# Recurrence of a hybrid transformer layer on 8 cores: another order of the four engines' work, substitution as single steps, one mask on GpSimd

## What was changed

It reorders the parts in the loops of TensorE, ScalarE and VectorE, and cuts some parts up so that they can be placed singly:

- the eight picks are single parts (`pick`), seven ahead of the first `turn` and one behind it with `identity`; all 21 instructions of the substitution are single parts, counted by one semaphore `block_step`, and lie between other instructions;
- `operands` is cut in five (`reading`, `rates`, `removal`, `key_scale`, `written`), placed at five points;
- the mask of `kept` goes from VectorE to GpSimd, as two affine selects of 64 partitions, behind the copy of `v_st`;
- TensorE issues `scores` ahead of `rhs`, `turns` ahead of the second `solve`, `ends` of the second half ahead of the second level's `xt_ps` product, and `from_keys` for c = 0 ahead of the third `level_w`; ScalarE copies `raw` ahead of `p` and makes the exponentials ahead of the second `u`, the key factors ahead of `tok`.

The diff, cut to its core:

```diff
         def from_values(self, v):
-            pe.wait_ge(kept_done, v + 1)
-            pe.wait_ge(turn_done, 2 * v + 2)
+            pe.wait_ge(kept_done, 2 * v + 2)
+            pe.wait_ge(turn_done, 2 * v + 1)
...
-        def keys(self, v):
-            dve = self.eng
-            wait(dve, p_mm, 2 * (v - 2))
-            dve.wait_ge(raw_done, v + 1)
-            self.link(nc.vector.copy_predicated(kept[v % 3][:], keep.m_strict[:].rearrange("p (e u) t -> p e u t", e=2), raw[v % 2][:, :, 1]))
-            dve.sem_inc(kept_done, 1)
...
+        def substitute(self, v, steps):
+            dve, x = self.eng, x_block[v % 2]
+            for n in steps:
+                j = BLOCK - 2 - n // 3
+                right = slice(j + 1, BLOCK)
+                dve.wait_ge(block_step, SUB * v + PICKS + 1 + n)
...
         def _(act):
+                if blocked:
+                    t.scores(v + 1)
                 if solved:
                     t.rhs(v - 1, 0)
-                if blocked:
-                    t.scores(v + 1)
...
                 if here:
                     t.x(v, 1)
+                if made:
+                    t.exps(v + 2)
                 if solved:
                     t.solve(v - 1, 1)
                 if made:
-                    t.exps(v + 2)
+                    t.key_factors(v + 2)
                 if blocked:
                     t.turns(v + 1, 0)
-                if made:
-                    t.key_factors(v + 2)
...
                 nc.gpsimd.tensor_copy(v_st[:], seg(rk, slice(T_V, T_V + PAIRS), v)).then_inc(v_done, 1)
+                pool.wait_ge(v_done, v + 1)
+                wait(pool, p_mm, 2 * (v - 2))
+                pool.wait_ge(raw_done, v + 1)
+                for x in range(2):
+                    nc.gpsimd.affine_select(out=kept[v % 3][rows(x)],
+                                            in_=raw[v % 2][rows(x), :, 1], compare_op=ALU.is_ge, fill=0.0,
+                                            base=-1, pattern=[[0, 2], [0, PAIRS], [1, NEAR]], channel_multiplier=-1).then_inc(kept_done, 1)
+                    pool.wait_ge(kept_done, 2 * v + x + 1)
```

More of the change, by code:

```diff
@@ L932, in operands, with rates, removal @@
+        def rates(self, v):
+            dve = self.eng
+            dve.wait_ge(exp_done, v + 1)
+            dve.wait_ge(th_done, v + 1)
+            wait(dve, bk_done, v)
+            nc.vector.scalar_tensor_tensor(a_e[:], th[:, 1], 1.0, inv[:], ALU.add, ALU.mult).then_inc(rate_done, 1)
+        def removal(self, v):
+            dve = self.eng
+            dve.wait_ge(rate_done, v + 1)
             wait(dve, turn_mm, 2 * (v - 1))
             wait(dve, out_mm, v - 1 - EMIT)
-            dve.wait_ge(th_done, v + 1)
@@ new lines, in identity @@
+        def identity(self, v):
+            dve = self.eng
+            dve.wait_ge(block_step, SUB * v + PICKS)
+            wait(dve, x1t_done, v - 1)
+            nc.vector.tensor_tensor(x_block[v % 2][:], block[:], keep.block_ident[:], ALU.add).then_inc(block_step, 1)
+        def substitute(self, v, steps):
[4 more added lines that the diff above has]
+                dve.wait_ge(block_step, SUB * v + PICKS + 1 + n)
+                if n % 3 == 0:
+                    row_j = [i - i % BLOCK + j for i in range(32)]
+                    nc.vector.stream_shuffle(row[:, :, right], x[:, :, right], row_j).then_inc(block_step, 1)
+                elif n % 3 == 1:
+                    nc.vector.tensor_tensor(row[:, :, right], row[:, :, right],
+                                            block[:, :, j:j + 1].broadcast_to([P, HEADS, BLOCK - 1 - j]), ALU.mult).then_inc(block_step, 1)
+                else:
+                    nc.vector.tensor_tensor(x[:, :, right], x[:, :, right], row[:, :, right], ALU.add).then_inc(block_step, 1)
@@ L1159, in _ @@
                 if blocked:
-                    t.blocks(v + 1)
-                    t.keys(v + 1)
+                    t.pick(v + 1, range(0, 7))
                 if here:
@@ L1172, in _ @@
                 if blocked:
[L1173 removed]
+                    t.substitute(v + 1, range(3, 7))
                 if here:
```

115 lines of the change are left out of this document (66 added, 49 removed).

## What the kernel has to compute

```python
def step(S, inp):
    r_t, w_t, k_t, v_t, kk_t, a_t = inp
    s_kk = jnp.einsum('bhvk,bhk->bhv', S, kk_t)
    S = S * w_t[:, :, None, :] - s_kk[..., None] * (kk_t * a_t)[:, :, None, :] + v_t[..., None] * k_t[:, :, None, :]
    y = jnp.einsum('bhvk,bhk->bhv', S, r_t) if emit else None
    return S, y
```

## Where the time went without the edit

| what | us |
|---|---|
| median of 3 runs | 898.56 (898.14 to 944.98) |
| the profiled execution as a whole | 896.64 |
| its span, first to last instruction, slowest core | 894.9 |
| spans of the eight cores | 884.8 to 894.9 |
| PE, DVE, ACT, POOL busy over the span | 738.5, 431.2, 308.6, 105.9 |
| recurrence, first `raw` to the last output copy | 302.76 to 648.61 |

### Its profile

One profiled execution on the slowest core, in us unless ns is written; L12 is line 12 of the kernel. 1 busy time (PEld: TensorE's weight loads), 2 busy tenths in 40 slices (PEclk: granted clock), 3 DMA queues, 4 the chain that ended last, 5 costly groups with the idle time before them and its releaser, 6 DMA issues. The chain is left out here.

```text
span 894.9 us, 19991 instructions; the slowest of 8 cores (884.8 to 894.9 us)
## 1 busy us (share of the span) xinstructions
PE 738.5 (83%) x8580; PEld 556.5 (62%) x8580; DVE 431.2 (48%) x992; ACT 308.6 (34%) x668; POOL 105.9 (12%) x205
## 2 busy tenths in 40 slices
PE   5967999999995877767777777657798989979996
PEld 1345877888884266666666666656654446769942
DVE  1388268730112547767677766764247004333222
ACT  3354122200200456556455566532232224530001
POOL 8523212121202000000000001000030400000000
PEclk9969999999997979999999999978979999999999
DMA  9920101001214500000000003000066845007750
GB/s 267 334 87 24 48 23 48 24 24 48 67 63 147 167 23 3 3 3 3 2 4 2 3 3 120 2 3 2 3 240 186 299 122 208 1 1 249 269 212 24
DMA packets 16892, 75.14 MB, mean 84 GB/s; under 512 B 1826, under 2 KB 2082, under 8 KB 14500
## 3 DMA queue, kind: packets, MB, share of 16 engines
q1 hardware_dynamic: 16372, 71.90, 23.9%
q10 hardware_dynamic: 432, 1.97, 0.6%
HBM read 71.37 MB, written 2.49 MB: 83 GB/s over the span
## 5 line engine op out<-in xcount | busy, mean ns | idle before, releaser
L393 PE MATMUL in_ps<-h_hi,in_hi 128*128 128x512 f32 (+1 forms) x312 | 80.6, 367 | 9.0 <-ACT h_hi L523 9.0
L393 PE MATMUL in_ps<-h_lo,in_hi 128*128 128x512 f32 (+1 forms) x312 | 79.4, 363 | 3.1 <-DVE h_lo L426 1.4
L393 PE MATMUL in_ps<-h_hi,in_lo 128*128 128x512 f32 (+1 forms) x312 | 78.9, 362 | 0.0
L705 PE MATMUL w_ps<-xm,raw 64*64 64x64 f32 x1248 | 48.0, 230 | 34.1 <-DVE xm L996 33.8
L705 PEld LDWEIGHTS w_ps<-xm,raw 64*64 64x64 f32 x1248 | 42.4, 143 | 40.8 <-DVE xm L996 40.8
L393 PEld LDWEIGHTS in_ps<-h_hi,in_hi 128*128 128x128 f32 x312 | 53.1, 192 | 19.6 <-ACT h_hi L523 10.3
L393 PEld LDWEIGHTS in_ps<-h_lo,in_hi 128*128 128x128 f32 x312 | 52.4, 190 | 14.3 <-DVE h_lo L426 3.2
L393 PEld LDWEIGHTS in_ps<-h_hi,in_lo 128*128 128x128 f32 x312 | 52.5, 190 | 10.0 <-POOL in_lo L476 0.5
L695 PE MATMUL xt_ps<-xt,wp 64*64 64x64 f32 x832 | 30.0, 222 | 25.5 <-DVE wp L986 25.4
L476 POOL TENSOR_TENSOR in_lo<-in_raw,in_hi 128x1024 fp32r<-128x1024 f32 x13 | 32.1, 2466 | 154.7 <-ACT in_hi L496 154.7
L950 DVE COPY_PREDICATED block<-m_block,raw 128x64 f32<-128x64 uint8 x104 | 24.3, 234 | 46.6 <-ACT raw L862 43.4
(11 more groups left out here) (285 smaller groups left out, 1420.5 us busy)
## 6 DMA issues: line engine op xcount, KB each, us to landing
rk<-w_in_dram SPq DMA_DIRECT2D x22, 512.0 KB, 6.0
wm<-wm_dram SPq DMA_DIRECT2D x8, 1024.0 KB, 19.3
in_raw<-w_in_dram SPq DMA_DIRECT2D x16, 512.0 KB, 3.6
rk<-w_merge_dram SPq DMA_DIRECT2D x3, 2048.0 KB, 7.7
gate_raw<-w_merge_dram SPq DMA_DIRECT2D x3, 2048.0 KB, 11.5
br_w<-w_merge_dram SPq DMA_DIRECT2D x6, 1024.0 KB, 14.3
x_in<-x_dram SPq DMA_DIRECT2D x10, 512.0 KB, 22.6
po_w<-w_out_dram SPq DMA_DIRECT2D x1, 4096.0 KB, 15.5
```

The source lines that it names most:

```text
L393: last = nc.tensor.matmul(out_ps[:, b, a:e], w[:, b, k * P:(k + 1) * P], h[:, k, a:e], start=k == 0 and w is w_hi and h is hi, stop=k == K ...
L705: last = nc.tensor.matmul(w_ps[rows(x), h, :], raw[v % 2][rows(x), h // PAIRS, 0, h % PAIRS, :], xm[rows(x), h, :], start=True, stop=True)
```

## A guess before measuring

Bound: a chain of hand-overs between four part-full engines, 23.04 us per step (24.66 with a swap). Gain 59.7 + 2.1 - 2.7 - 4.4 = 54.7 off 896.64 gives 841.9, plus 1.9: 844 us; range 832 to 866.

## Measured

The kernel now needs 7.0% less time.

The changed kernel takes 837.13 us, median of 4 runs (830.75 to 846.33), for 898.35 of the kernel before on the same chip: ratio 0.930, 95% interval 0.920 to 0.940. A second timing, in five rounds, gave 830.34 us and 0.923 (0.920 to 0.926). The profiled execution took 833.26 us with a span of 831.5, so 63.4 of span are gone, where the prediction's sum had 54.7.

What follows compares the result with a forecast made beforehand.

Steps and rivals of the forecast that it cites:

- (a): Up to transpose 1: kept-key mask leaves VectorE, saving 0.72 us and a 0.22 wait; transpose ready at about 2.27.
- (b): GpSimd's two selections, 0.66 us each, hold two of VectorE's picks; 0.8 lost, first transpose at 2.73.
- (c): Transpose 1 to mask 3: TensorE's queue sets 4.86 anyway, mask at 5.0; contention costs 0.14 us per step.
- (d): Mask 3 to transpose 2: five small substitution steps beside the scan instead of three; 2.75 us, transpose at 7.75.
- (e): Transpose 2 to mask 4: one operand comes in, fewer substitution steps; 2.35 us for 2.40, mask at 10.1.
- (f): Mask 4 to transpose 3: TensorE's earlier `ends` removes VectorE's 2.24 us idle; 2.7 us, transpose at 12.8.
- (g): Transpose 3 to mask 5: two operands left there instead of five; 2.1 us for 3.85, mask at 14.9.
- (h): Mask 5 to end of `raw`: scores ahead of rhs, 3.95 us for 4.41; period 18.85, with swap 19.25.
- A: Rival: GpSimd's selections slow, 2 us each, or holding more than picks; 2.7 us per period lost, 874 us; chance 0.12.
- B: Rival: selections over 2.9 us each cancel the gain; kernel slower, 914 us at 3.8 each; chance 0.04.
- C: Rival: reordering only moves waits because TensorE's queue is late; period 22 to 23, taken as 887 us; chance 0.08.
- D: Rival: picks are not held and the clock stays at its upper level; 8.6 us better, 835 us; chance 0.06.

## Looking back

### Why the prediction was right, and where it was not

Marks in us after T, the end of `raw`; measured in a period with a swap ahead of it (T = 419.88) and in one without (T = 401.54). Both have a swap at their end; the period from 383.21, which has none there, differs from the second by at most 0.03 at every mark:

| mark | before | predicted | swap ahead | none ahead |
|---|---|---|---|---|
| transpose 1 (a, b) | 3.28 | 2.73 | 2.63 | 2.59 |
| mask 3 (c) | 5.36 | 5.0 | 4.95 | 4.77 |
| transpose 2 (d) | 8.02 | 7.75 | 7.56 | 7.39 |
| mask 4 (e) | 10.42 | 10.1 | 9.98 | 9.81 |
| transpose 3 (f) | 14.79 | 12.8 | 12.58 | 12.41 |
| mask 5 (g) | 18.64 | 14.9 | 14.55 | 14.37 |
| next `raw` ends (h) | 23.04 | 18.85, swap 19.25 | 18.68 | 18.34 |

- **(a), (b) right.** A selection takes 657 ns for 660, and seven picks 2.65 to 2.67 instead of 1.86. The picks are held beside GpSimd's selections, which read: up to 697 ns, none over 242 beside memsets. By the rule of the Trainium skill (SBUF — State Buffer, Who interferes with whom) the later of two such instructions waits in full. The trace agrees, now for a predicated copy too: the held picks end 0.07 to 0.09 behind the selections (402.43 for 402.34, 403.15 for 403.08).
- **(c) right, and it is what made the contention harmless.** The prediction gave it 0.14 per step although 0.8 is lost on VectorE, since TensorE's `ends` stands ahead of `w_ps`. It does: `ends` runs 423.12 to 423.80 and `w_ps` starts at 423.64, 3.76 behind T (3.55 predicted), though the transpose is done at 423.22. Taking it away altogether gave 1.0 over twelve periods with memsets and nothing that the timing can tell with the mask back, while doubling it cost 0.7 to 1.0 a step.
- **(f), (g) right**, in place and size: 2.60 from mask 4 to transpose 3 (predicted 2.7), 1.97 from there to mask 5 (2.1 predicted). What the prediction called a floor, 2.08, was 0.11 too high: `w_ps` starts 0.77 behind the transpose (433.23) and takes 1.15, and mask 5 starts 0.05 behind its end.
- **(h) right in mechanism.** 3.97 from mask 5 without a swap ahead (3.95 predicted). The swap's share was mis-sized: 0.4 predicted, and the six periods with a swap at their end are 18.35 to 18.73, where the two without are 18.23 and 18.33. The swap ahead does delay the spread by 0.4 (it starts 0.57 behind T for 0.16, at 420.45 and 401.70), but the picks end as late as it does, so the first transpose moves by 0.04 only. The exchange of scores and rhs alone brings all of the swap's 2.1, as the run with scores first shows.
- **(d), (e) nearly right**: 2.61 from mask 3 to transpose 2 (2.75 predicted) and 2.42 from there to mask 4 (2.35). Up to mask 5 all marks came a little early, by 0.05 to 0.35 with a swap ahead and by 0.14 to 0.53 without, and the step as a whole is 0.5 to 0.6 under the sum.
- **The two losses added at the end, 2.7 for the clock and 4.4 for a queue without slack, were the wrong terms.** Their 7.1 us are the largest error of the sum. In the recurrence neither came: the clock over it is 0.98 where it was 0.93, and all eight middle periods are under their sums. At a step's end, where the clock fell to 0.50 behind 1.39 us of idle time ahead of `rhs` (441.50), TensorE now idles 0.68 (419.45) and 0.47 (437.98) and the step is granted 1.00; that the shorter idle time is the reason is argued, not tested. The 5.4 of which the prediction took half is worked out from no row that it shows. Over their sums were only the first (22.3 for 22.0), the second (19.3 for 18.6) and the first emitting one (20.2 for 19.9); the last was 21.9 for 22.4.
- **The tail gave 4.2 instead of 2.1** (3.4 as a mean over the cores). No run takes it apart.
- **What chance did.** The slowest core of this execution lost 4.4 us behind the recurrence, in a stage that the change does not touch, and started 0.8 later. Both are scatter between cores, by the table of cores above. In the sum for this core the terms not predicted (2.1 in the tail, 4.7 in the periods' sum of 59.7, 7.1 of losses that stayed away) outweigh them: 54.7 + 13.9 - 5.2 = 63.4. Without the scatter the gain would lie further from the forecast's 54.7, near the 66.5 of the mean over the cores: the time fell in the forecast's range with the gain sized too low, mostly by losses that did not come.
- **The signs.** Starts of `raw` are 18.2 to 18.7 apart, under the 18.9 to 19.7 that were named, and alike with and without a swap, as forecast. VectorE's share near 90% is met over the eight middle periods (132.54 of 147.69) and not over the recurrence as named: 215.62 of 277.19 is 78%, since it is busy 62% of the first two periods and 45% of what follows the twelfth.
- **Rivals.** A and B need selections of 2 us and over 2.9; they took 0.66. C needed TensorE's queue to be late: it is busy 16.3 to 16.8 of a step, under the 17.2 that were counted for it, and it waits in the middle of a step for VectorE's mask (0.52 at 430.63), not the other way round. D was right on the clock, which stays high in the recurrence, and wrong on the picks, which are held.
- **What I had wrong about the change as a whole** only an experiment showed: I had treated the orders of the engines as terms to be added. That was harmless for the prediction, which followed the finished order, but it failed when I priced half of the change by it: the run with VectorE's order alone gained 10.9 where at least 24 was expected.

### What to carry to other kernels

Read a pipeline of part-full engines as marks in one period: what lies between two marks beyond the product's own time is order, and each such piece names the instruction that has to move. An order is priced whole, not engine by engine: VectorE's new order alone gained 10.9 us of 64.4, and cost more at two places because the partner's order was not there. Moving an instruction to an idle engine is worth only what is left after it holds up the neighbour that reads the same memory; here it freed 0.72 and held 0.8. And a stage is compared on all cores before a difference on the slowest is put down to the change: with the old order, too, there is a core that loses as much behind the recurrence (250.1 for a mean of 243.8).

### What the runs showed of the hardware that was not expected

- A predicated copy with data and mask in SBUF (233 ns) was stretched to up to 697 ns beside a GpSimd selection of 657 ns that reads SBUF, and not at all (242 ns at most) beside a GpSimd memset of the same area (518 ns).
- An affine select over 64 partitions x 512 takes 657 ns, one over 128 x 512 658 ns: half the partitions cost the same.
- Cores of one execution are granted different clocks in the same stage: in the first 50.4 us behind the recurrence 0.86 to 0.97 in the kernel before, 0.83 to 0.93 and 0.86 to 0.97 in two executions of the changed one, 0.83 to 1.00 with the mask alone moved. The same 32 products of 128x512 took 595 ns each on some cores and 649 to 696 on others, and the rest of the span 239.7 to 250.7 us. What decides it between cores is not settled here.
